# The up projection of the last feed-forward part with split tokens standing and split weights moving

### Which function is being tuned?

```python
def conv_ffn(h, w_gate, w_up, dw_w, dw_b, w_down):   # D = 1024, D_FF = 2816
    g = causal_dwconv(h @ w_gate, dw_w, dw_b)        # 3 taps over positions
    return (jax.nn.silu(g) * (h @ w_up)) @ w_down

for layer in range(2):
    h = rms_norm(x, mix_norm_g[layer])
    x = x + mixer(layer, h)                          # convolution and attention, then a gMLP
    h = rms_norm(x, ffn_norm_g[layer])
    x = x + conv_ffn(h, w_gate[layer], w_up[layer], dw_w[layer], dw_b[layer], w_down[layer])
```

### What does the change do?

- The up projection no longer has its weights standing. The 128 token columns, split once into uh and ul (8 tiles of 128x128 each), stand, and split weights move, in three passes, 512 output features at a time: five groups of four blocks and one of two (256 columns). Weight tiles are laid out for this.
- All up and down tiles (44, before 22) go through the same four split buffers, in the order of USED.
- An up group comes out with positions on partitions. ScalarE copies it to SBUF and multiplies by the root of each position (rtok, got by a one-column matmul), and TensorE transposes it block by block; VectorE's product reads the transposed block in PSUM. Its multiplication of the up block by the roots is gone.
- Groups are turned behind a down, at the blocks in TURN_AT_BLOCK. Downs come four blocks behind the gate.
- The first group is computed whole in block 0; the others take one tile in each of the blocks 1 to 18.
- Gate tiles come two in a pair.

```diff
-LAG = 2
-LAST = []
-for b in range(FB + LAG):
-    if b < FB:
-        LAST.append(("g", b))
-    if b >= LAG and (b - LAG) % 2 == 0:
-        LAST.append(("d", (b - LAG) // 2))
+GROUPS, LAG = (FB + 3) // 4, 4
+UPS = range(1, FB - 3)
+def group_size(j):
+    return min(4, FB - 4 * j)
+def up_tile(b):
+    return 1 + (b - 1) // 4, (b - 1) % 4
+LAST, USED = [("g", 0), ("u", 0, 0), ("u", 0, 1)], [("u", 0, t) for t in range(4)]
+for b in range(1, FB + LAG):
+    if b in UPS:
+        j, t = up_tile(b)
+        if t % 2 == 0:
+            LAST.append(("u", j, t // 2))
+        USED.append(("u", j, t))
+    if b < FB and b % 2 == 0:
+        LAST.append(("g", b // 2))
+    if b >= LAG:
+        if (b - LAG) % 2 == 0:
+            LAST.append(("d", (b - LAG) // 2))
+        USED.append(("d", b - LAG))
 LAST_PAIR = {what: P_FFN1 + i for i, what in enumerate(LAST)}
 NPAIRS = P_FFN1 + len(LAST)
+USE = {what: i for i, what in enumerate(USED)}
+SPLIT_PAIR = [(LAST_PAIR[(*what[:-1], what[-1] // 2)], what[-1] % 2) for what in USED]
 LAST_SLOTS = 4
-def split_at(b):
-    i = b - LAG - 1 + LAST_SLOTS
-    return i if LAST_SLOTS <= i < FB else None
+HIGH_AT = {0: (4, 5), 1: (6, 7), 2: (8, 9), 3: (10,)}
+HIGH_AT.update({b: (2 * b + 3, 2 * b + 4) for b in range(4, FB - 3)})
+HIGH_AT.update({b: (b + FB,) for b in range(FB - 3, FB)})
+LOW_AT = {0: (4, 5), 1: (6,), 2: (7, 8), 3: (9, 10), 4: (11,)}
+LOW_AT.update({b: (2 * b + 2, 2 * b + 3) for b in range(5, FB - 2)})
+LOW_AT.update({b: (b + FB,) for b in range(FB - 2, FB)})
+assert sorted(sum(HIGH_AT.values(), ())) == sorted(sum(LOW_AT.values(), ())) == list(range(LAST_SLOTS, len(USED)))
+TURN_AT_BLOCK = {1: 0, 4: 1, 8: 2, 12: 3, 16: 4, 19: 5}
...
             def last_gate(b):
-                pair = LAST_PAIR["g", b]
+                pair = LAST_PAIR["g", b // 2]
                 landed(pair)
                 if b >= 2:
                     pe.wait_ge(g_ext, FB + b - 1)
                 else:
                     pe.wait_ge(x_add, 2 * KB + 3)
-                plain(pair, 0, bank(b % 2, 0, OUT), hn, 2, MIX,
-                      (lambda k: pe.wait_ge(hn_done, 2 * KB + k + 1)) if b == 0 else None).then_inc(f_used, 1)
-                if b >= 2:
-                    pe.wait_ge(up_out, FB + b - 1)
-                plain(pair, 1, bank(2 + b % 2, 0, P), hn, 4, MIX).then_inc(f_used, 1)
+                plain(pair, b % 2, bank(b % 2, 0, OUT), hn, 2, MIX,
+                      (lambda k: pe.wait_ge(hn_done, 2 * KB + k + 1)) if b == 0 else None).then_inc(f_gate, 1)
             def residual():
                 for m in range(KB):
                     pe.matmul(bank(5 + m // 4, m % 4 * P, (m % 4 + 1) * P), x[:, m, 4:MIX], ident[:], start=m % 4 == 0, stop=False)
+            def token_roots():
+                pe.wait_ge(st_exp, 5)
+                pe.matmul(bank(7, 0, 1), rstdN[:, 4:MIX], ident[:, 0:1], start=True, stop=True).then_inc(rt_done, 1)
             def split_ready(i):
                 pe.wait_ge(f_lo, i + 1)
                 return wh1[i % LAST_SLOTS], wl1[i % LAST_SLOTS]
+            def last_up(j, t):
+                if t == 0:
+                    if j == 0:
+                        pe.wait_ge(ul_done, 1)
+                    elif j >= 2:
+                        pe.wait_ge(ut_done, j - 1)
+                n = P * group_size(j)
+                per = 1024 // n
+                w = split_ready(USE["u", j, t])
+                for kk in range(per):
+                    k, ks = per * t + kk, slice(kk * n, (kk + 1) * n)
+                    mm = passes(bank(up_bank(j), 0, n), (uh[:, k, :], ul[:, k, :]), (w[0][:, ks], w[1][:, ks]), k == 0, k == KB - 1)
+                mm.then_inc(f_used, 1)
+            def last_turn(j):
+                pe.wait_ge(ut_done, j + 1)
+                if j == 1:
+                    pe.wait_ge(rt_in, 1)
+                elif j >= 2:
+                    pe.wait_ge(f_hid, 4 * (j - 1))
+                for i in range(group_size(j)):
+                    mm = pe.transpose(bank(turned_bank(j), i * P, (i + 1) * P), ut[:, j % 2, i * P:(i + 1) * P], ident[:])
+                mm.then_inc(ut_turn, 1)
             def last_down(b, half, w):
                 ks = slice(half * HALF, (half + 1) * HALF)
                 return passes(bank(5 + half), (hidh[:, b % 4, :], hidl[:, b % 4, :]), (w[0][:, ks], w[1][:, ks]), False, b == FB - 1)
+            def down_whole(b):
+                w = split_ready(USE["d", b])
+                pe.wait_ge(f_hidl, b + 1)
+                for half in range(2):
+                    mm = last_down(b, half, w)
+                mm.then_inc(f_used, 1)
             for b in range(FB):
+                if b in UPS:
+                    last_up(*up_tile(b))
                 last_gate(b)
                 if b == 0:
                     norm_stats(3)
                     residual()
+                    for t in range(4):
+                        last_up(0, t)
+                    token_roots()
                 if b >= LAG:
-                    w = split_ready(b - LAG)
-                    pe.wait_ge(f_hidl, b - LAG + 1)
-                    for half in range(2):
-                        mm = last_down(b - LAG, half, w)
-                    mm.then_inc(f_dused, 1)
+                    down_whole(b - LAG)
+                if b in TURN_AT_BLOCK:
+                    last_turn(TURN_AT_BLOCK[b])
+            down_whole(FB - LAG)
             for half in range(2):
-                for b in range(FB - LAG, FB):
-                    w = split_ready(b)
+                for b in range(FB - LAG + 1, FB):
+                    w = split_ready(USE["d", b])
                     pe.wait_ge(f_hidl, b + 1)
                     mm = last_down(b, half, w)
                     if half:
-                        mm.then_inc(f_dused, 1)
+                        mm.then_inc(f_used, 1)
                     elif b == FB - 1:
                         mm.then_inc(f_down, 1)
...
             def last_split(i):
-                pair = LAST_PAIR["d", i // 2]
+                pair, half = SPLIT_PAIR[i]
                 act.wait_ge(w_in[SLOT[pair]], LANDED[pair])
                 if i >= LAST_SLOTS:
-                    act.wait_ge(f_dused, i - LAST_SLOTS + 1)
+                    act.wait_ge(f_used, i - LAST_SLOTS + 1)
                 else:
                     act.wait_ge(y_f, GB)
-                act.activation(wh1[i % LAST_SLOTS][:], ring[SLOT[pair]][:, i % 2 * 1024:(i % 2 + 1) * 1024], ACT.Copy).then_inc(f_hi, 1)
+                act.activation(wh1[i % LAST_SLOTS][:], ring[SLOT[pair]][:, half * 1024:(half + 1) * 1024], ACT.Copy).then_inc(f_hi, 1)
+            def up_out_last(j):
+                n = P * group_size(j)
+                if j == 0:
+                    act.wait_ge(rt_done, 1)
+                    act.activation(rtok[:], bank(7, 0, 1), ACT.Copy).then_inc(rt_in, 1)
+                    act.wait_ge(rt_in, 1)
+                if j >= 2:
+                    act.wait_ge(ut_turn, j - 1)
+                act.wait_ge(f_used, USE["u", j, group_size(j) - 1] + 1)
+                act.activation(ut[:, j % 2, 0:n], bank(up_bank(j), 0, n), ACT.Copy, scale=rtok[:, 0:1]).then_inc(ut_done, 1)
             def hidden_high(b):
                 act.wait_ge(f_hid, b + 1)
                 if b >= 4:
-                    act.wait_ge(f_dused, b - 3)
+                    act.wait_ge(f_used, USE["d", b - 4] + 1)
                 act.activation(hidh[:, b % 4, :], hidf[:, b % 2, :], ACT.Copy).then_inc(f_hidh, 1)
             for m in range(KB):
                 norm_square(3, m, KB + 3 + m + 1)
                 if 1 <= m <= LAST_SLOTS:
                     last_split(m - 1)
+            act.wait_ge(hn_done, 3 * KB)
+            act.activation(uh[:], hn[:, :, 4:MIX], ACT.Copy).then_inc(uh_done, 1)
             norm_root(3)
             act.preload_act_table_set(SILU)
             for b in range(FB):
+                if b in TURN_AT_BLOCK:
+                    up_out_last(TURN_AT_BLOCK[b])
+                early = 1 if b < FB - 3 else 0
                 gate_tap(FB + b, P)
-                if split_at(b):
-                    last_split(split_at(b))
+                for i in HIGH_AT[b][:early]:
+                    last_split(i)
                 gate_silu(FB + b, P)
-                hidden_high(b)
-            act.wait_ge(f_dused, FB)
+                for i in HIGH_AT[b][early:]:
+                    last_split(i)
+                if b == 1:
+                    hidden_high(0)
+                if b:
+                    hidden_high(b)
+            act.wait_ge(f_used, len(USED))
...
             def last_low(i):
-                pair = LAST_PAIR["d", i // 2]
+                pair, half = SPLIT_PAIR[i]
                 dve.wait_ge(f_hi, i + 1)
-                dve.tensor_tensor(wl1[i % LAST_SLOTS][:], ring[SLOT[pair]][:, i % 2 * 1024:(i % 2 + 1) * 1024],
+                dve.tensor_tensor(wl1[i % LAST_SLOTS][:], ring[SLOT[pair]][:, half * 1024:(half + 1) * 1024],
```

(58 more changed lines are left out.)

### What did one profiled run look like?

The page is one execution under the profiler, slowest core; times in us unless marked ns, Lnnn a source line. Parts: engine busy times, 40 slices in busy tenths (PEclk is TensorE's granted clock), DMA queues, the critical chain, the costliest instruction groups (busy, mean ns, idle before and its releaser), DMA issues.

```text
span 482.0 us, 9009 instructions; the slowest of 8 cores (478.5 to 482.0 us)
## 1 busy us (share of the span) xinstructions
PE 463.9 (96%) x3638; PEld 439.8 (91%) x3638; DVE 228.5 (47%) x676; ACT 164.1 (34%) x368; POOL 38.2 (8%) x79
## 2 busy tenths in 40 slices
PE   3899999999999999999999999999999999999997
PEld 3798997776798999999999999999999999999996
DVE  2459877777422422332233412445251565656553
ACT  4437643654242311111111331311232434434341
POOL 4000000000103930000000200000041000000000
PEclk9999999999999999999999999999999999999999
DMA  8899630412099999999999999999999799950001
GB/s 200 256 325 330 229 113 18 152 55 88 0 290 320 342 340 337 343 328 346 315 343 336 347 332 330 338 322 349 339 294 282 232 301 332 324 194 1 1 2 44
DMA packets 18330, 117.71 MB, mean 244 GB/s; under 512 B 2160, under 2 KB 2416, under 8 KB 5104
## 3 DMA queue, kind: packets, MB, share of 16 engines
q1 hardware_dynamic: 17568, 115.49, 72.7%
q10 hardware_dynamic: 720, 1.64, 1.1%
HBM read 116.59 MB, written 0.52 MB: 243 GB/s over the span
## 4 chain that ended last, share of the span: by engine, by line
PE 87%; DMA 4%; DVE 4%; ACT 3%; issue 1%; SPq 0%; DVEq 0%
PE ps L501 46%; PE ps L506 17%; PE ps L757 8%; PE ps L846 6%; DMA ring<-wstream 4%; PE ps L721 3%; DVE acc L1194 1%; PE ps L594 1%; PE ps L706 1%; PE ps L617 1%; PE ps L811 1%; PE ps L628 1%; DVE wl L1155 0%; DVE hn L1339 0%; ACT wh L909 0%
## 5 line engine op out<-in xcount | busy, mean ns | idle before, releaser
L501 PE MATMUL ps<-hn,ring 128*128 128x130 f32 (+2 forms) x1920 | 226.1, 275 | 1.5 <-issue 0.9
L501 PEld LDWEIGHTS ps<-hn,ring 128*128 128x128 f32 x1920 | 221.7, 191 | 4.0 <-issue 1.2
L1090 ACT ACTIVATE tC<-tG,par 128x132 f32<-128x132 f32 (+1 forms) x44 | 21.8, 496 | 120.5 <-DVE tG L1353 120.4
L1352 DVE TENSOR_TENSOR tG<-ps,rstdN 128x130 f32<-128x130 f32 (+1 forms) x44 | 12.9, 293 | 77.2 <-PE ps L501 77.1
L757 PE MATMUL ps<-hid,ring 128*128 128x130 f32 x352 | 42.8, 275 | 0.9 <-DVE hid L1383 0.9
L757 PEld LDWEIGHTS ps<-hid,ring 128*128 128x128 f32 x352 | 41.0, 191 | 1.1 <-issue 1.1
L1194 DVE SCALAR_TENSOR_TENSOR acc<-a,par,acc 128x132 f32<-128x132 f32 x120 | 33.7, 351 | 0.3 <-ACT acc L934 0.3
L501 PE MATMUL ps<-hf,ring 128*128 128x162 f32 (+1 forms) x128 | 20.7, 326 | 9.8 <-DMA ring<-wstream 9.8
L470 POOL TENSOR_TENSOR ssum<-ssum,sq 128x130 f32<-128x130 f32 (+1 forms) x21 | 13.3, 634 | 209.9 <-ACT sq L1073 209.0
L501 PEld LDWEIGHTS ps<-hf,ring 128*128 128x128 f32 x128 | 20.0, 216 | 10.1 <-DMA ring<-wstream 10.1
L846 PE MATMUL ps<-u,ring 128*128 128x130 f32 x256 | 28.8, 275 | 0.0
(11 more groups left out here) (197 smaller groups left out, 566.1 us busy)
## 6 DMA issues: line engine op xcount, KB each, us to landing
ring<-wstream SPq DMA_DIRECT2D x101, 1024.0 KB, 19.0
xr<-xo SPq DMA_DIRECT2D x4, 608.0 KB, 18.5
bm<-bias ACTq DMA_DIRECT2D x5, 320.0 KB, 2.9
ring<-wstream SPq DMA_DIRECT2D x2, 512.0 KB, 7.6
ringk<-wstream SPq DMA_DIRECT2D x1, 1024.0 KB, 19.5
ringv<-wstream SPq DMA_DIRECT2D x1, 1024.0 KB, 22.3
bm<-bias SPq DMA_DIRECT2D x3, 320.0 KB, 20.6
wspr<-wsp SPq DMA_DIRECT2D x1, 512.0 KB, 3.4
```

What stands on the lines that cost most here:

```text
L501: mm = pe.matmul(out, weights(n, half, k), src[:, k, c0:c1], start=k == 0, stop=k == KB - 1)
L1090: act.activation(tC[:, b % 2, 0:n + 2], tG[:, b % 2, 2:n + 4], ACT.Identity, scale=col(dw + 2), bias=col(dw + 3)).then_inc(g_tap2, 1)
```

### What were the times without the change?

| | |
|---|---|
| time, median of 3 runs | 484.05 us |
| time of the profiled execution | 483.79 us |
| its span on the slowest core | 482.0 us |
| PE busy | 463.9 us (96%) |
| DVE busy | 228.5 us (47%) |
| ACT busy | 164.1 us (34%) |
| granted clock of PE, by core | 0.999 to 1.0 |

### What happened to the run time?

Run time went up by 1.9%.

| | before | after |
|---|---|---|
| time, median | 484.15 us | 496.18 us |
| lowest of six executions | 483.86 us | 488.66 us |
| ratio after / before | | 1.0188, interval 1.0151 to 1.0225 |
| profiled execution: time, span | 483.79, 482.0 us | 495.98, 494.1 us |
| DVE, ACT busy | 228.5, 164.1 us | 246.6, 191.0 us |

The kernel is slower by 1.9%, and its time varies from 488.66 to 496.44 us, with one execution of 526.10 us.

A forecast was written before the change was run, and what follows sets the result against it. TensorE was taken as the limit: 8.8 us saved, less 0.5 (narrow group), 3.3 (transposes) and 0.3 (roots), about 4.7; less about 1 late wait and 0.2 hand-overs, 3.5 us faster: 480.5 us, range 477.5 to 484.5.

The forecast's parts named there:

- The saving on TensorE: Last feed-forward part: up half as six split passes saves 0.40 us a block, 8.8 in 22; after added costs about 4.7.
- the 0.15 charged: TensorE, last feed-forward part: the 22 added transposes cost 2.5 to 6 us together, taken as 3.3 us.
- the narrow last group: Last up group, only 256 columns wide: it gives back about 0.5 us of the 8.8 us saved on TensorE.
- VectorE needs 4.2 us a block, under TensorE's 4.7, so the middle holds: Middle blocks of the last part: VectorE, followed with ScalarE, takes 4.2 us a block, so TensorE at 4.7 stays the limit.
- Hand-overs early in the part cost perhaps 0.2 us: Early in the last feed-forward part: hand-overs between engines cost perhaps 0.2 us in total.
- The lag makes the last down wait about 1 us: Blocks 19 to 21: TensorE needs about 3.2 us, VectorE 3.5 to 4.2, so the last down waits about 1 us.
- The rival that was named: ScalarE and VectorE waiting stretch blocks to 5.1 us; TensorE waits 0.4 us in 15 blocks: 486.5 us; no own chance given.

### Why was the prediction wrong?

The prediction was 480.5 us, 3.5 us faster, in a range of 477.5 to 484.5 us. It came out at 496.18 us, a ratio of 1.0188.

**The main cause is that TensorE pauses, and that its clock goes down after the pause.** In block 4 of the last part (counted from 0) TensorE waits 1.91 us for ScalarE's copy of an up group. Six of eight cores then run their passes 0.43 us apart, not 0.23, for some 3 us, and about 11 us after the pause both cores of one pair go to 0.81 of the clock until the end (spans of 494.1 and 490.5 us against 482.0 to 486.0 us). With ScalarE's copy moved one block earlier, and nothing else, the kernel took 485.23 us, a ratio of 1.0032, and had no fall before the last blocks. Where the changed kernel had no pair of cores that stayed low, it took 487.24 to 488.98 us (1.0084 on one chip); in the seven executions with such a pair it took 494.60 to 497.12 us. So the pause and its short fall are some 0.5% of the 1.9, the lasting low clock another 1.0% (some 7 us in an execution that has it), and the 0.3 to 0.4% left are the order of ScalarE and VectorE in the last blocks (0.85%, told below) less the gain on TensorE. That the pause costs its length and brings the short fall is shown by putting it in and taking it out; that it also brings the lasting low clock is likely and not quite shown, as told below.

**The saving on TensorE: right.** The forecast was that TensorE's own work falls by 4.7 us in all, and to 4.7 us a block. Measured, a block takes 4.69 us on average against 4.96. Over the last part of core 3, from its first gate to the copy of the result, the length went from 111.4 us (367.50 to 478.91) to 115.9 us (367.05 to 482.97); taking off 1.9 us of pause, 1.6 of slow passes behind it, 4.7 of waits at the end and 1.8 of slow passes there leaves 105.9, so that 5.5 us were saved (before, this core waited for no other engine there). The transposes were nearer 0.1 us each than the 0.15 charged, and the narrow last group gave back 0.1 us (24 passes at 0.12 us in place of 12 at 0.23), not 0.5.

**"VectorE needs 4.2 us a block, under TensorE's 4.7, so the middle holds": right for the steady blocks.** Where VectorE follows without waiting, a block takes 4.06 us there, and from 403 us on it waits 0.4 us for TensorE in most blocks and 0.85 us in every fourth.

**"Hand-overs early in the part cost perhaps 0.2 us": this step failed first, with 1.91 us measured, and more behind it.** The engines were followed by their lengths in a steady block, and not through block 4, where three orders meet: the group's last tile is done at the start of TensorE's block 4, ScalarE is then still in its block 3, and it copies the group only behind that block's SiLU and rounding. TensorE had its gate and a down to do, 3.2 us, and waited 1.91 us more. ScalarE had 0.63 us idle ahead of its block 3 tap; with the copy (0.67 us) put there, the transposes followed the down at once.

**The clock was not in the sum at all.** All cores had 0.999 to 1.0 before, and the forecast priced every wait at its own length. A pause of 2.26 us put into the kernel before made it 487.47 us, a ratio of 1.0070, 3.4 us for 2.3 of pause, with three of eight cores at the lower level behind it. In the Trainium skill, "TensorE: Matmul & The Clock Gate" (section "What's actually happening"), the clock is 1.2 GHz for an idle TensorE and 2.4 GHz for a busy one; the 0.43 and 0.23 us between passes agree with these two levels (0.23 us is a little above half of 0.43).

**The lasting 0.81 is a second effect, and only partly settled.** It shows in both cores of a pair within the same microsecond, windows of core 4 and core 5 of the changed kernel:

```profile
402.00:403.00 1.00, 1.00 (x5) 0.82 (x5) 1.00 (x3) 0.80 (x2) 0.00 (x0) 0.93 1.02 369
403.00:404.00 1.00, 1.00 (x5) 0.82 (x5) 0.96 (x4) 0.67 (x2) 0.00 (x0) 0.81 1.03 344
```

```profile
402.00:403.00 1.00, 1.00 (x5) 0.81 (x4) 0.96 (x3) 0.67 (x4) 0.00 (x0) 0.89 1.05 360
403.00:404.00 1.00, 1.00 (x9) 0.95 (x9) 0.86 (x2) 1.00 (x2) 0.00 (x0) 0.81 0.95 287
```

A pair stayed low in 7 of 12 executions of the changed kernel, in 2 of 6 with the copy early and a pause of 2.03 us from another wait, in 1 of 4 (weaker) with a pause of 1.94 us in block 9; in none of 22 executions with the copy early and no pause in the middle, or one of 1.75 us, in none of three of the kernel before with a pause, and in none of 37 of the kernel before as it is, beside these. So a pause of 1.9 us or more went with it; that the changed kernel's denser mix of split passes is needed too rests on those three executions alone.

Two things stay open. First, the share was 3 of 4 on one chip and 0 of 3 on another, and neither of these two ran the changed kernel without its pause, so that the chip is not quite excluded as what kept those 22 clear. Against it stands one trace from the former chip: with the copy early and the pause in block 9, all eight cores held 1.00 up to that pause, which began at 410 to 413 us, past the 405 us at which the changed kernel's pair went down there. On the chip with 0 of 3, too, one of the executions of over 500 us had two cores of the other die at 0.962 and 0.961.

Second, a clock as low as this is not this kernel's alone. The executions of over 500 us, not counted here, have pairs of neighbouring cores at a mean clock of 0.81 to 0.94; there are 5 among 47 of the kernel before (the clocks of four are on record), and 3 among 25 of the changed kernel with the copy early and no pause in the middle, or one of 1.75 us. No trace shows one, and whether the pause starts the same thing is not known. What sets the changed kernel's pairs apart is where they fall: within 2 us of 404 us in both traces, and so with nearly the same mean clock, 0.958 to 0.967, in each of the seven.

The same page of the Trainium skill (section "Seeing it yourself") tells of a peak-current limit that takes a whole die to 13/16 of the clock when several of its cores run dense matmuls. The 0.81 is that level. The rest differs, and the measurement decides: here it is a pair of cores and not the die, and the kernel before, with eight busy cores, held 0.996 to 1.0 on every core in those 37 executions. Why the limit, if it is that, comes in after a pause and not without one was not tried further.

**"The lag makes the last down wait about 1 us": right in kind, too small.** TensorE waited 1.18 and 3.49 us at the end where no core was slowed, and the fallen clock added 1.8 us to the last twelve passes. In these blocks ScalarE splits a tile behind the SiLU and ahead of the rounding that the last downs wait for; the prediction took 3.5 to 4.2 us for a block there, and it was 4.4 (hidden rows ready at 473.50 and 477.92 us). With the split ahead of the SiLU as well as the copy early the kernel took 481.46 us, ratio 0.9947, 3.8 us less than with the copy early alone. That is 2.4 us faster than before, where the forecast was 3.5 us; one wait of 2.07 us and slow passes behind it are left at the end.

**The rival that was named** was that ScalarE and VectorE stretch the blocks in the middle to 5.1 us, with 486.5 us. Blocks were not stretched; the waits sat at block 4 and at the end.

### What carries over to other kernels?

When work moves between engines, follow the first turn of every new hand-over through each engine's order, and the last blocks too: the lengths in a steady block say nothing about them. On a TensorE that was never idle, price a new pause of about 2 us above its length (2.5 to 3.4 us here), and with a risk of much more where all cores are dense; read the granted clock of every core in windows behind it before blaming the arithmetic. Here two one-line changes of ScalarE's order, worth 2.5 to 11 us and 3.8 us, decided between slower and faster.

### What did the runs show of the hardware that was not expected?

- In the one trace with a pause of 1.75 us the clock stayed at 1.00 behind it on all eight cores; in the six with a pause of 1.91 to 2.26 us it fell to the lower level on three to six of eight. The cores of one execution differ with the same pause.
- The lower level began up to about 1 us after the work resumed and lasted some 3 us (core 4: from 392.8 to about 396 us, the pause having ended at 391.8).
- A third clock of 0.81 showed, with passes 0.26 us apart, held from 402 or 405 us to the end, in both traces that have it on both cores of one pair, and also on a core that had had no short fall.
- Split passes with 256 moving columns start every 0.12 us (456.15, 456.27 and so on, core 3): half the columns cost about half the 0.23 us, and the weight load stays hidden.
